# Attention with scores made keys first: four heads at once, the maximum from a sweep of its own

## The diff under test

The stage works on units: one tile of 128 queries and the four heads of one key head, 32 units in all, 16 steps of 128 keys in each. Scores are made with the keys on the partitions and the 4 x 128 queries as 512 columns, so the exponentials come out in the layout that the weighing needs, and the transposes of probabilities are gone. The maximum comes from a separate sweep: the product of the key's first part with both parts of the queries, with queries on the partitions, 1024 keys at a time, for the unit that follows. Its negative is turned to a row by four small products and stands in the 65th row of the queries' second operand, opposite a row of ones in the keys' rest. A column of ones in the values gives the row sums. The weighing has three products of 512 columns in each step in place of two of 256 columns for each pair of heads and 128 keys. Maximum chunks are 1024 wide and not 512. The first and last tile pairs are written out and the loop runs over the six pairs between.

```diff
+    STEPS = TILES
+    UNITS = 2 * TILES
+    S_RING, P_RING, PARTS_RING = 3, 4, 8
+    LAG = 4
...
-        v_parts = sb("v_parts", [P, TILES, K, P], F32R)
-        fold = sb("two_identities", [P, ATT_D])
-        kT = sb("kT", [P, K, 2, SEQ], F32R)
-        sc = ps("scores", [P, C, 512])
+        v_first, v_rest = sb("v_first", [P, TILES, K, P], F32R), sb("v_rest", [P, TILES, K, ATT_D], F32R)
+        k_first, k_rest = sb("k_first", [P, K, SEQ], F32R), sb("k_rest", [P, K, SEQ], F32R)
+        q_parts, q_shift = sb("q_parts", [P, 2, H, P], F32R), sb("q_shift", [P, 2, H, P], F32R)
+        q_tok = sb("q_tokens", [P, 2, H, 2, ATT_D])
...
+                    dve.wait_ge(filled, 1)
+                    blank = fill[:, :, :, :].rearrange("p a h c -> p (a h c)")
+                    pad = P - ATT_D - 1
+                    by_pad = blank[:, 0:1].unsqueeze(2)
+                    dve.tensor_copy(by_head(v_first[:, :, :, :])[:, :, ATT_D + 1:], by_pad.broadcast_to([P, TILES * K, pad]))
+                    dve.tensor_scalar(by_head(v_first[:, :, :, :])[:, :, ATT_D:ATT_D + 1], by_pad.broadcast_to([P, TILES * K, 1]), 1.0, None, ALU.add)
+                    dve.tensor_copy(q_shift[HALF:P, :, :, :], fill[HALF:P, :, :, :])
+                    dve.tensor_copy(k_rest[HALF:P, 0, :], blank[HALF:P, :])
+                    dve.tensor_copy(k_rest[HALF:P, 1, :], blank[HALF:P, :]).then_inc(filled, 1)
+                    dve.wait_ge(filled, 2)
                     for g in range(K):
+                        dve.tensor_scalar(k_rest[HALF:HALF + 1, g, :], blank[HALF:HALF + 1, :], 1.0, None, ALU.add)
+                    dve.wait_ge(v_rounded, 1)
+                    dve.tensor_tensor(by_head(v_rest[:, :, :, :]), by_head(v_in[:, :, :, :]), by_head(v_first[:, :, :, :])[:, :, 0:ATT_D].bitcast(F32), ALU.subtract)
+                    for g in range(K):
+                        dve.wait_ge(k_rounded, g + 1)
+                        dve.tensor_tensor(banks(k_rest[0:HALF, g, :]), turned_k[g][0:HALF, :, :], banks(k_first[0:HALF, g, :].bitcast(F32)), ALU.subtract)
+        st = ps("scores_by_key", [P, S_RING, 512])
+        mx = ps("scores_by_query", [P, 2, 512])
+        po = ps("pv", [P, 2, 512])
+        misc = ps("turned_d", [P, 512])
+        prob = sb("probs", [P, P_RING, 512])
+        p_first, p_rest = sb("probs_first", [P, PARTS_RING, 512], F32R), sb("probs_rest", [P, PARTS_RING, 512], F32R)
...
+        SWEEP = {0: 0, 2: 1, 3: 2, 5: 3, 7: 4, 8: 5, 10: 6, 12: 7}
+        O_COPY, O_TURN, Q_TURN, SHIFT, SHIFT_TURN, SHIFT_SET = 5, 7, (9, 11), 13, 14, 15
...
+        def all_pairs(eng, tile):
+            for j in range(2):
+                tile(0, j)
+            with eng.Fori(1, TILES // 2 - 1) as i:
+                for j in range(2):
+                    tile(i, j)
+            for j in range(2):
+                tile(TILES // 2 - 1, j)
...
             def _(pe):
-                def score(n, h, j, c, free):
-                    if free is not None:
-                        pe.wait_ge(exped.sem, free)
-                    for part in range(2):
-                        ins = pe.matmul(sc[:, c, :], qT[:, j, h, :], kT[:, h // GROUP, part, c * 512:(c + 1) * 512], start=part == 0, stop=part == 1)
-                    ins.then_inc(scored.sem, 1)
+                def score(un, kt):
+                    n = un.step(kt)
+                    if n == 0 and not un.first:
+                        pe.wait_ge(*exped.last(un.u))
+                    elif n >= S_RING or not (isinstance(un.i, int) and un.i == 0):
+                        pe.wait_ge(*exped.now(un.u, kt - S_RING + 1))
+                    if kt == 0:
+                        pe.wait_ge(*shift_set.now(un.u))
+                    out, keys = st[:, n % S_RING, :], slice(kt * P, (kt + 1) * P)
+                    pe.matmul(out, k_first[:, un.g, keys], flat(q_parts[:, un.j, group(un.g), :]), start=True, stop=False)
+                    pe.matmul(out, k_rest[:, un.g, keys], flat(q_shift[:, un.j, group(un.g), :]), start=False, stop=True).then_inc(scored.sem, 1)
+                def sweep(un, x):
+                    if x == 0:
+                        pe.wait_ge(*q_ready.now(un.t))
+                    if not (un.first and x == 0):
+                        pe.wait_ge(*peaked.now(un.u, x))
+                    h, half = un.g * GROUP + x // 2, x % 2
+                    for c in range(2):
+                        ins = pe.matmul(mx[:, c, :], q_parts[:, un.j, h, :], k_first[:, un.g, (2 * half + c) * 512:(2 * half + c + 1) * 512], start=True, stop=True)
+                    ins.then_inc(swept.sem, 1)
+                def weigh(un, kt):
+                    pe.wait_ge(*rest_ready.now(un.u, kt + 1))
+                    if kt == 0 and not (un.first or un.second):
+                        pe.wait_ge(*o_copied.now(un.u - 2))
+                    n = un.step(kt) % PARTS_RING
+                    out = po[:, un.g, :]
+                    pe.matmul(out, v_first[:, kt, un.g, :], p_first[:, n, :], start=kt == 0, stop=False)
+                    pe.matmul(out[0:ATT_D, :], v_rest[:, kt, un.g, :], p_first[:, n, :], start=False, stop=False)
+                    pe.matmul(out, v_first[:, kt, un.g, :], p_rest[:, n, :], start=False, stop=kt == STEPS - 1).then_inc(weighed.sem, 1)
...
-                def turn(n, h, c):
-                    pe.wait_ge(*(parts_ready.now(n, c - TB + 1) if c >= TB else parts_ready.last(n)))
-                    pe.wait_ge(*exped.now(n, c + 1))
-                    for q in range(4):
-                        ins = pe.transpose(tr[:, c % TB, q, :], prob[:, h % 2, (4 * c + q) * P:(4 * c + q + 1) * P], ident[:, :])
-                    ins.then_inc(turned.sem, 1)
...
+                def turn_shift(un):
+                    pe.wait_ge(*shift_ready.now(un.u))
+                    for h in range(GROUP):
+                        ins = pe.matmul(misc[HALF:HALF + 1, h * P:(h + 1) * P], shift[:, h:h + 1], ident[:, :], start=True, stop=True)
+                    ins.then_inc(shift_turned.sem, 1)
+                def turn_output(un):
+                    pe.wait_ge(*o_copied.now(un.u))
+                    for h in range(GROUP):
+                        ins = pe.transpose(misc[:, h * P:h * P + ATT_D + 1], o_turned[:, h * P:(h + 1) * P], ident[0:ATT_D + 1, 0:ATT_D + 1])
+                    ins.then_inc(folded.sem, 1)
+                def tile(i, j):
+                    for un, kt in steps(i, j):
+                        score(un, kt)
+                        if not un.last:
+                            if kt in SWEEP:
+                                sweep(un.next(), SWEEP[kt])
+                            if kt == SHIFT_TURN:
+                                if un.g == 0 and has_next_tile(un):
+                                    pe.wait_ge(*q_ready.now(un.t + 1))
+                                elif not un.first:
+                                    pe.wait_ge(*finished.now(un.u - 1))
+                                turn_shift(un.next())
+                        if kt == O_TURN and not un.first:
+                            pe.wait_ge(*shift_set.now(un.u))
+                            turn_output(un.back())
+                        if kt in Q_TURN and un.g == 0 and has_next_tile(un):
+                            b = Q_TURN.index(kt)
+                            if b:
+                                pe.wait_ge(*q_ready.now(un.t + 1, 1))
+                            elif un.first:
+                                pe.wait_ge(*shift_set.now(un.u))
+                            else:
+                                pe.wait_ge(*finished.now(un.u - 1))
+                            turn_queries(*following(i, j), b)
+                        e = earlier(un, kt, LAG)
+                        if e:
+                            weigh(*e)
...
+                start = Unit(0, 0, 0)
+                for x in range(2 * GROUP):
+                    sweep(start, x)
+                turn_shift(start)
+                all_pairs(pe, tile)
+                for kt in range(STEPS - LAG, STEPS):
+                    weigh(END, kt)
+                pe.wait_ge(*finished.now(END.u - 1))
+                turn_output(END)
...
+                def top_of(un, x):
+                    dve.wait_ge(*swept.now(un.u, x + 1))
+                    dve.tensor_reduce(peak[:, x // 2, x % 2:x % 2 + 1], flat(mx[:, :, :]), AX.X, ALU.max).then_inc(peaked.sem, 1)
+                def minus_max(un):
+                    dve.wait_ge(*peaked.now(un.u))
+                    if not un.first:
+                        dve.wait_ge(*shift_turned.last(un.u))
+                    dve.tensor_reduce(shift[:, :], peak[:, :, :], AX.X, ALU.max, negate=True).then_inc(shift_ready.sem, 1)
+                def rest_of(un, kt):
+                    n = un.step(kt)
+                    dve.wait_ge(*first_ready.now(un.u, kt + 1))
+                    if n >= PARTS_RING or not (isinstance(un.i, int) and un.i == 0):
```

(139 more changed lines are left out.)

171 lines of the change are left out of this document (36 added, 135 removed).

## The computation

```python
def bidir_gqa_blocks(q, k, v):          # q (1, 2048, 8, 64), k and v (1, 2048, 2, 64)
    ...
    def one_block(q_blk):               # 128 queries
        s = jnp.einsum('bqkgd,bskd->bkgqs', q_blk, k).astype(jnp.float32) * scale
        p = jax.nn.softmax(s, axis=-1).astype(v.dtype)
        return jnp.einsum('bkgqs,bskd->bqkgd', p, v)
```

## The kernel as it stood

| what | value |
|---|---|
| median of 3 runs | 3582.39 us |
| the profiled execution, its own time | 3577.03 us |
| its span in the trace | 3575.4 us |
| TensorE busy over the whole span | 3131.1 us (88%) |
| VectorE, ScalarE busy over the whole span | 2453.5 us (69%), 1946.2 us (54%) |
| in the attention stage, from 1800 to 1900 us: TensorE, VectorE, ScalarE busy | 96.08, 87.73, 77.47 us of 100 |
| granted TensorE clock there | 1.00 |
| from 1377 to 2300 us: TensorE, VectorE, ScalarE busy | 856.26, 778.15, 674.44 us of 923 |

### Profiler output for the unedited kernel

How to read it: one execution, slowest core, us unless ns; L and a number is a source line. 1 busy time by engine, 2 the same in 40 slices (tenths; PEclk the granted TensorE clock), 3 DMA queues, 4 the chain that set the end, 5 groups by cost and what they waited for, 6 DMA issues and landing times. The chain is left out here.

```text
span 3575.4 us, 59046 instructions
## 1 busy us (share of the span) xinstructions
PE 3131.1 (88%) x19008; PEld 2697.2 (75%) x19008; DVE 2453.5 (69%) x3741; ACT 1946.2 (54%) x3348; POOL 547.1 (15%) x597
## 2 busy tenths in 40 slices
PE   7996999499999996999999999799179999999960
PEld 5774877399999995888888888688168888888850
DVE  4555655545554445888888888555379999999956
ACT  4433553233333334777777777322068888878843
POOL 1110000255554530000000000000311011101112
PEclk9998999699999997999999999899589999999985
DMA  4224122211112114000000000454376799968828
GB/s 156 99 100 134 59 71 83 90 60 59 59 62 79 65 36 107 16 18 12 15 18 16 14 9 7 167 186 163 108 254 240 271 351 397 348 246 323 311 97 314
DMA packets 283653, 466.71 MB, mean 131 GB/s; under 512 B 65413, under 2 KB 138117, under 8 KB 282522
## 3 DMA queue, kind: packets, MB, share of 16 engines
q1 hardware_dynamic: 256042, 375.76, 30.6%
q0 software_dynamic: 20736, 65.07, 5.0%
q10 hardware_dynamic: 6768, 24.64, 1.7%
HBM read 358.45 MB, written 107.00 MB: 130 GB/s over the span
## 5 line engine op out<-in xcount | busy, mean ns | idle before, releaser
L1430 DVE TENSOR_REDUCE row_max<-scores 128x1 f32<-128x512 f32 x512 | 351.2, 686 | 54.9 <-PE scores L1340 52.9
L1507 ACT ACTIVATE probs_T<-probs_turned 128x512 fp32r<-128x512 f32 x512 | 295.3, 613 | 163.7 <-PE probs_turned L1354 163.7
L1340 PE MATMUL scores<-kT,qT_tile 128*128 128x512 f32 x1024 | 357.7, 431 | 29.2 <-ACT probs L1499 27.8
L1441 DVE TENSOR_TENSOR probs_T<-probs_turned,probs_T 128x512 fp32r<-128x512 f32 x512 | 341.8, 684 | 35.1 <-ACT probs_T L1507 28.0
L1365 PE MATMUL pv<-probs_T,v_parts 128*128 128x256 f32 x2080 | 352.5, 292 | 0.0
L1499 ACT ACTIVATE probs<-scores,minus_max 128x512 f32<-128x512 f32 x512 | 344.5, 693 | 5.8 <-DVE minus_max L1436 5.8
L1354 PE MATMUL probs_turned<-ident_d,probs 128*128 128x128 f32 x2048 | 316.7, 277 | 7.4 <-DVE probs_T L1441 1.4
L1365 PEld LDWEIGHTS pv<-probs_T,v_parts 128*128 128x128 f32 x2080 | 293.6, 189 | 29.3 <-ACT o_by_channel L1516 10.6
L1354 PEld LDWEIGHTS probs_turned<-ident_d,probs 128*128 128x128 f32 x2048 | 239.1, 140 | 74.5 <-DVE probs_T L1441 39.2
L2208 DVE TENSOR_TENSOR w_piece_rest<-w_up_slots,w_piece_first 128x2048 fp32r<-128x2048 f32 x94 | 215.5, 2293 | 54.5 <-ACT w_piece_first L2129 54.5
L2129 ACT ACTIVATE w_piece_first<-w_gate_slots 128x2048 fp32r x94 | 180.9, 1924 | 122.5 <-issue 70.3
(11 more groups left out here) (438 smaller groups left out, 7639.7 us busy)
## 6 DMA issues: line engine op xcount, KB each, us to landing
w_gate_slots<-in_w_gate SPq DMA_DIRECT2D x32, 2048.0 KB, 13.2
w_up_slots<-in_w_up SPq DMA_DIRECT2D x32, 2048.0 KB, 16.0
w_down_slots<-in_w_down SPq DMA_DIRECT2D x32, 2048.0 KB, 9.7
scratch_y<-y_block ACTq DMA_DIRECT2D x47, 512.0 KB, 6.4
scratch_y<-zeros_g SPq DMA_DIRECT2D x17, 512.0 KB, 6.9
x_in<-in_x SPq DMA_DIRECT2D x16, 512.0 KB, 4.0
scratch_xT<-xT_tile POOLq DMA_DIRECT2D x16, 512.0 KB, 4.5
scratch_feat<-features SPq DMA_DIRECT2D x8, 1024.0 KB, 4.2
```

The costliest lines, as they stand in the source:

```text
L1340: ins = pe.matmul(sc[:, c, :], qT[:, j, h, :], kT[:, h // GROUP, part, c * 512:(c + 1) * 512], start=part == 0, stop=part == 1)
L1430: own.mark(dve.tensor_reduce(peak[:, h % 2, c:c + 1], sc[:, c, :], AX.X, ALU.max))
L1441: dve.tensor_tensor(part_of(h, 1, c), tr[:, c % TB, :, :], part_of(h, 0, c).bitcast(F32), ALU.subtract).then_inc(parts_ready.sem, 1)
L1507: act.activation(part_of(h, 0, c), tr[:, c % TB, :, :], ACT.Copy).then_inc(first_ready.sem, 1)
```

## A guess before measuring

Three nearly equal engines, TensorE at 23.3 us a unit, were to take 25.0 us with waits: 44 us saved over 32 units, some 8 us back at the start, net about 37 us, giving 3545 us (range 3505 to 3605).

## Timing with the edit

Slower: a run takes 1.7% more time than it did.

The changed kernel takes 3640.17 us (median of 4 runs, 3638.19 to 3643.5) against 3582.07 us, a ratio of 1.0168 with a 95% interval of 1.0156 to 1.018. It is slower by 58 us, less than 2% but clear of the noise. The profiled execution took 3638.19 us, its span is 3636.6 us.

What follows compares the result with a forecast made beforehand.

Steps and rivals of the forecast that it cites:

- TensorE's work falls to 23.3 us a unit: TensorE's queue in the attention stage: 96 products at 0.23 us, 22.1 us, plus some twelve turns, 1.2 us.
- VectorE and ScalarE within some 1.5 us of TensorE: Engine loads a unit: VectorE 22.1 us, ScalarE 22.3 to 23.6 us, both close to TensorE's 23.3 us.
- One wait a unit on TensorE, 1.2 us, and 0.7 us on ScalarE: Each unit's end: TensorE's next first score waits for ScalarE's shift, 1.2 us; ScalarE then waits for that score, 0.7 us.
- The start, some 8 us with the constants: Stage start: first unit's sweep unhidden, constants of ones and zeros written on VectorE before the keys; some 8 us back.
- The way to the other side: Attention stage slower: a late maximum delays scores and exponentials, waits pass round; 27 us a unit, near 3610 us; slower 0.15.
- forecast gain of 1.4 us a unit: Attention stage's units: 25.0 us each, 1.4 us below the kernel before, worth 44 us over 32 units.

## Afterwards

### Why the prediction was wrong

It said 3545 us and faster; measured were 3640 us, 58 us slower than before.

**TensorE's work falls to 23.3 us a unit: too low.** That figure was added up from 0.23 us a product and 0.1 us a turn. Taking every wait out of the timeline leaves 24.05 us. The 0.75 us between are mostly the four small products that turn the shift, which took 0.96 us as eight instructions and not 0.4 us, and the products behind a turn or a wait, which cost up to 0.35 us. That it falls at all shows in the busy time only: 816.66 us over the whole stage, where it was 831.67 us before, 0.5 us less a unit. By the steps between 1600 and 2100 us it stayed at about 24.3 us a unit.

**VectorE and ScalarE within some 1.5 us of TensorE: too high.** Forecast were 22.1 us a unit for VectorE and 22.3 to 23.6 us for ScalarE, as sums of durations. Between 1600 and 2100 us VectorE was busy 367.78 us and ScalarE 347.69 us, 20.9 and 19.7 us in a unit of 28.4 us. Neighbouring instructions overlap: a copy started 0.49 us after an exponential that lasts 0.60 us. No engine was full.

**One wait a unit on TensorE, 1.2 us, and 0.7 us on ScalarE: this is the step that failed.** The wait for the shift was there, 1.34 us. But the forecast looked at one meeting point and there are four in TensorE's queue. The sweep's wait for the maximum before it (0.84 us), the turns of the next queries (1.09 us) and the turn of the shift (0.55 us) were left out. Waits came to 3.9 us a unit and not the 1.7 us that the forecast had above its 23.3 us, which makes 27.9 us, not 25.0. Over 32 units the 2.9 us are 93 us, 69 us of waits and 24 us of work, beside a miss of 95 us in the whole kernel.

**The start, some 8 us with the constants: a size.** The constants were written while the keys' loads were still under way: TensorE's first work on the keys began 15.9 us behind the stage's first load, as before. The first unit's sweep took 20.3 us, since its chunks run in series, with TensorE at a granted clock of 0.50. The first exponential came 19.8 us later in the stage than before, and 5.6 us were won back behind the last, which leaves 14 us and not 8. With two rooms for that sweep the kernel took 3629.74 us, 10.4 us less.

**The way to the other side** was named, a unit of 27 us and 3610 us: a late maximum delays the next score, the score buffer of three steps does not absorb it, and waits pass round. The side was right, and a late maximum did hold up what stands behind the sweep in TensorE's queue, by 0.84 us of the 3.9 us a unit. But no wait of TensorE for room in the score buffer is in the trace's list from 1600 to 2100 us, and this way was given a chance of 0.15.

**The main cause of the outcome** is waits in TensorE's in-order queue for results of VectorE and ScalarE. Moving only the copy of the shift ahead of an exponential took the kernel from 3640.17 to 3599.88 us, and moving the weighing ahead of the turns as well to 3571.01 us, 69 us in all and below the kernel before (ratio 0.9967, 0.9954 to 0.9981), with not one instruction less. The waits sit mostly in one kind of unit: every second unit also turns the next tile's queries and took 30.6 us, the others 26.1 us, against 26.4 us before.

**How far that holds.** The waits are not each a cost of its own to the end. Without the product of the values' rest, 3.6 us of TensorE's work a unit, the kernel took 3594.57 us, and 2.2 of the 3.6 us came back as longer waits. With the shift, the weighing ahead of the turns and the weighing also ahead of the sweep the kernel took 3573.81 us, and the turns' waits grew by as much as the sweep's shrank. So about 1.8 us of wait a unit remain in both of these kernels. They stand in the round from TensorE through VectorE's one queue and back, where the sweep has one room, and output, queries and shift share one bank. Which of these two would have to be doubled was not tried and stays open. With the two rooms for the first sweep on top the kernel took 3565.43 us, still 20 us above the forecast of 3545 us.

The Trainium skill, "TensorE: Matmul & The Clock Gate", section "Architectural detail: the array is 16× 32×32, not 1× 128×128", says that TensorE may pull weight loads ahead of matmuls under way. In the changed kernel's trace no product passed the waiting one at a unit's end: the score product that waited for the shift started at 1811.12 us, 1.60 us behind the product ahead of it, with none between them.

### What to carry to other kernels

When work is reordered into a pipeline over three engines, list every wait in the in-order queue of the engine that paces it, and for each the time from the result's start to the place in the queue that needs it: here four waits, of 0.6 to 1.3 us a unit each, made a forecast gain of 1.4 us a unit into a loss of 1.5 us. Compare the new work with the old work, both without their waits: here both come to about 24.3 us a unit, so TensorE had next to nothing to gain. Look at units of different kinds one by one: here the average of 27.9 us hid units of 26.1 and of 30.6 us. Put work that is ready ahead of work that waits, and a copy that another engine waits for ahead of work that is wanted later. A stage that prepares the next unit under the present one pays for the first unit in full, in series, and here at half TensorE's clock.

### What the runs showed of the hardware

- In the changed kernel a float32r product of 512 columns starts about 0.23 us after the one before it at a granted clock of 1.00. That holds also where only 64 columns of weights are loaded (133 to 138 ns a load against 186 to 196 ns): the product of the values' rest, half as tall in its output, is not cheaper.
- The four float32 products with one column of weights that turn the shift appear as eight instructions, 0.96 us together, while four transposes of queries take 0.41 us.
- Before, an exponential of 128x512 with a row sum and a bias for each row lasted 693 ns and had a further instruction of 213 ns behind it; in the changed kernel, without both, it lasted 597 ns. Which of the two the 96 ns belong to was not tried. The row sum now comes from a column of ones in the values, inside products of 512 columns that step at the same 0.23 us.
- Copying one partition of 512 elements took ScalarE 587 ns, nearly what 128 partitions take (590 ns).
